# Opening of a hybrid encoder: modulation blocks moved off GpSimd, two projection units interleaved, eight unused matmuls added

## What was changed

- GpSimd computes no opening block. Block 2 goes to TensorE (`ada_direct_pe`), block 6 to DVE.
- DVE writes the result of an opening block into the block's own weights (`ada_part`), no longer into the two shared tiles, and no longer waits for TensorE there.
- Block 2 stands behind the sums of squares in TensorE's program, ahead of the rstd rows. DVE computes block 6 between block 5 and the two `w_lo` of the first units.
- Each of the four direct blocks gets two more matmuls, one ahead of each half: `ident` times 512 columns of `x_res`, in 32 bits, into a part of `psum_gemm` that nothing reads. The first one waits until all eight tiles of `x_res` are copied.
- Units 0 and 1 are interleaved: k-step k of unit 0, then k-step k - 2 of unit 1.

```diff
+PAIR_LAG = 2
-ADA_PE, ADA_POOL, ADA_DVE = (0, 1, 4), (2, 6), (3, 5, 7)
+ADA_PE, ADA_DVE = (0, 1, 2, 4), (3, 5, 6, 7)
...
+        def ada_part(b):
+            if b < ADA_START:
+                return ada_w0[:, b // 2, 0, (b % 2) * 256:(b % 2) * 256 + 256]
+            return ada_r[b % 2][:]
...
-                if k == KT - 1 and b >= 2:
+                if k == KT - 1 and b >= ADA_START + 2:
                     dve.wait_ge(s_red, b - 1)
...
-        def ada_pool(pool, b):
...
             sums_pe(pe, O[:, 0])
+            ada_direct_pe(pe, 2)
...
         def ada_direct_pe(pe, b):
             w = ada_src(pe, b)
+            if b == 0:
+                pe.wait_ge(s_xC, KT)
             for m in range(2):
+                pe.matmul(pG[:, 1, HALF:], ident[:], X[:, b, 0:HALF], start=True, stop=True)
                 for k in range(KT):
...
         def first_mods_dve(dve):
             ada_dve(dve, ADA_DVE[1])
+            ada_dve(dve, ADA_DVE[2])
             for u in range(2):
                 split_lo(dve, u)
-            ada_dve(dve, ADA_DVE[2])
+            ada_dve(dve, ADA_DVE[3])
...
-            unit(0, hook=normed(pe, 0))
-            for u in range(1, U_XS):
+            for q in range(2):
+                pe.wait_ge(s_lo, q + 1)
+                ev_in_wait(pe, q)
+            for k in range(KT + PAIR_LAG):
+                if k < KT:
+                    last = gemm_tile(pe, 0, pG[:, 0], rh=Hh, rl=Hl, k_wait=normed(pe, 0), ks=(k,))
+                    if k == KT - 1:
+                        last.then_inc(s_used, 1)
+                if k >= PAIR_LAG:
+                    last = gemm_tile(pe, 1, pG[:, 1], rh=Hh, rl=Hl, k_wait=hook_of(1), ks=(k - PAIR_LAG,))
+            last.then_inc(s_used, 1)
+            for u in range(2, U_XS):
```

More of the change, by code:

```diff
@@ L160, in build @@
         s_adaL, s_mods = [sem("ada_loaded0"), sem("ada_loaded1")], sem("mods_done")
-        s_adaP, s_adaV, s_apc, s_avc = (sem("ada_batch_pool"), sem("ada_batch_dve"), sem("ada_step_pool"),
-                                        sem("ada_step_dve"))
+        s_adaV, s_avc = sem("ada_batch_dve"), sem("ada_step_dve")
         s_red = sem("ada_part_summed")
@@ L464, in ada_owner @@
         def ada_owner(b):
-            if b in ADA_POOL:
-                return s_adaP, ADA_POOL.index(b) + 1
             if b < ADA_START:
@@ L493, in ada_dve @@
                 else:
-                    dve.scalar_tensor_tensor(ada_r[b % 2][:], w[:, k], c, w[:, 0], ALU.mult, ALU.add).then_inc(s_adaV, 1)
-        def ada_pool(pool, b):
[L497 to L510, removed]
+                    dve.scalar_tensor_tensor(ada_part(b), w[:, k], c, w[:, 0], ALU.mult, ALU.add).then_inc(s_adaV, 1)
         def ada_pe(pe, b):
@@ L520, in ada_pe @@
             for m in range(2):
-                last = pe.matmul(pM[:, 1, 512 + 2 * b + m:513 + 2 * b + m], ada_r[b % 2][:, m * P:(m + 1) * P],
+                last = pe.matmul(pM[:, 1, 512 + 2 * b + m:513 + 2 * b + m], ada_part(b)[:, m * P:(m + 1) * P],
                                  ones[:, 0:1], start=True, stop=True)
@@ L693, in setup_pool @@
             pool.dma_start(f_dram, frow[:]).then_inc(s_fs, 16)
-            pool.wait_ge(s_cs, 1)
-            for b in ADA_POOL:
-                ada_pool(pool, b)
             pool.wait_ge(s_small, 1)
@@ L773, in ada_first_pe @@
         def ada_first_pe(pe):
-            for b in range(2, ADA_START):
+            for b in range(3, ADA_START):
                 if b in ADA_PE:
```

## What the kernel has to compute

```
cs = silu(c)
for i in range(2):
    mod = cs @ w_ada[i] + b_ada[i]                      # 6 * 1024 values
    shift1, scale1, gate1, shift2, scale2, gate2 = split(mod, 6)
    hm = rmsnorm(x, norm_g[i, 0]) * (1 + scale1) + shift1
    out = even_mixer(hm, ...) if i % 2 == 0 else odd_mixer(hm, ...)   # starts with hm @ w_in
    x = x + gate1 * rmsnorm(out, norm_g[i, 1])
    hf = rmsnorm(x, norm_g[i, 2]) * (1 + scale2) + shift2
    x = x + gate2 * rmsnorm(conv_glu(hf, ...), norm_g[i, 3])
```

## The kernel as it stood

| what | value |
|---|---|
| median of 3 runs | 3082.02 us |
| profiled execution's own time | 3093.99 us |
| span in that profile | 3092.1 us |
| mean granted TensorE clock | 0.975 |
| TensorE busy | 2972.6 us, 96% |
| VectorE busy | 1702.5 us, 55% |
| ScalarE busy | 1023.8 us, 33% |
| GpSimd busy | 207.6 us, 7% |
| chain that ended last | TensorE 89%, VectorE 6%, ScalarE 2% |

### Its profile

One profiled execution on the slowest core, in us unless ns is written; L12 is line 12 of the kernel. 1 busy time (PEld: TensorE's weight loads), 2 busy tenths in 40 slices (PEclk: granted clock), 3 DMA queues, 4 the chain that ended last, 5 costly groups with the idle time before them and its releaser, 6 DMA issues.

```text
span 3092.1 us, 34121 instructions
## 1 busy us (share of the span) xinstructions
PE 2972.6 (96%) x13945; PEld 2356.9 (76%) x13945; DVE 1702.5 (55%) x1994; ACT 1023.8 (33%) x1503; POOL 207.6 (7%) x151
## 2 busy tenths in 40 slices
PE   6899999999999999999998999999799999999999
PEld 5567776767768788888866888788686878888887
DVE  7777866655583333333367766676637433343435
ACT  2213336513241121121245555556524311121212
POOL 3420011162000000000000000000000000000000
PEclk7899999999999999999999999999799999999999
DMA  6455465015211111111130111112121311111203
GB/s 205 138 184 164 157 204 210 29 58 206 67 34 48 48 48 48 47 49 46 55 123 26 34 45 50 41 41 65 38 95 41 123 32 44 48 61 34 68 28 136
DMA packets 261687, 248.61 MB, mean 80 GB/s; under 512 B 7022, under 2 KB 234831, under 8 KB 261519
## 3 DMA queue, kind: packets, MB, share of 16 engines
q1 hardware_dynamic: 248518, 194.00, 20.3%
q0 software_dynamic: 12000, 48.61, 4.2%
q10 hardware_dynamic: 1040, 4.19, 0.3%
HBM read 213.55 MB, written 41.09 MB: 82 GB/s over the span
## 4 chain that ended last, share of the span: by engine, by line
PE 89%; DVE 6%; ACT 2%; issue 1%; DMA 0%; POOL 0%; SPq 0%; ACTq 0%; DVEq 0%; POOLq 0%
PE psum_gemm L217 14%; PE psum_gemm L218 14%; PE psum_gemm L221 14%; PE psum_misc L1761 8%; PE psum_gemm L2108 7%; PE psum_misc L217 4%; PE psum_misc L218 4%; PE psum_misc L221 4%; PE psum_gemm L320 3%; PE psum_misc L2172 3%; PE psum_gemm L2193 3%; PE psum_gemm L2181 2%; PE psum_misc L828 1%; DVE ada_w L492 1%; PE psum_gemm L2194 1%
## 5 line engine op out<-in xcount | busy, mean ns | idle before, releaser
L217 PE MATMUL psum_gemm<-h_hi,w_hi 128*128 128x512 f32 x1968 | 782.4, 398 | 21.1 <-POOL h_lo L403 10.1
L218 PE MATMUL psum_gemm<-h_lo,w_hi 128*128 128x512 f32 x1968 | 769.5, 391 | 0.0
L221 PE MATMUL psum_gemm<-h_hi,w_lo 128*128 128x512 f32 x1968 | 608.8, 391 | 0.0
L217 PEld LDWEIGHTS psum_gemm<-h_hi,w_hi 128*128 128x128 f32 x1968 | 371.3, 189 | 120.9 <-issue 34.3
L221 PEld LDWEIGHTS psum_gemm<-h_hi,w_lo 128*128 128x128 f32 x1968 | 371.2, 189 | 78.3
L218 PEld LDWEIGHTS psum_gemm<-h_lo,w_hi 128*128 128x128 f32 x1968 | 371.5, 189 | 77.1 <-issue 2.9
L1825 ACT ACTIVATE w_hi<-w_raw 128x1024 fp32r<-128x1024 f32 x108 | 113.9, 1056 | 374.7 <-PE psum_gemm L221 184.7
L199 ACT ACTIVATE w_hi<-w_raw 128x1024 fp32r<-128x1024 f32 x79 | 83.2, 1055 | 444.2 <-PE psum_gemm L221 314.9
L1937 DVE TENSOR_SCALAR gate_act<-gate_in,params 128x1024 f32<-128x1024 f32 x44 | 35.8, 813 | 321.8 <-ACT gate_in L1872 321.5
L1872 ACT ACTIVATE gate_in<-psum_gemm 128x1024 f32<-128x1024 f32 x42 | 43.3, 1030 | 477.1 <-PE psum_gemm L221 477.1
L1761 PE MATMUL psum_misc<-down_w,ffn_act_hi 128*128 128x512 f32 x704 | 188.4, 389 | 2.5 <-DVE ffn_act_lo L1959 2.5
(11 more groups left out here) (350 smaller groups left out, 4873.0 us busy)
## 6 DMA issues: line engine op xcount, KB each, us to landing
w_raw<-in_f_w_up SPq DMA_DIRECT2D x88, 512.0 KB, 3.8
ada_w<-in_w_ada SPq DMA_DIRECT2D x40, 1024.0 KB, 5.4
w_raw<-in_f_w_down SPq DMA_DIRECT2D x44, 512.0 KB, 3.4
w_raw<-in_e_w_in SPq DMA_DIRECT2D x29, 512.0 KB, 6.5
w_raw<-in_o_w_qkv SPq DMA_DIRECT2D x24, 512.0 KB, 3.9
ada_w_first<-in_w_ada SPq DMA_DIRECT2D x4, 2048.0 KB, 19.8
w_raw<-in_e_w_out SPq DMA_DIRECT2D x16, 512.0 KB, 4.8
skew_scratch<-bias_scratch POOLq DMA_DIRECT2D x1, 7680.0 KB, 49.8
```

The lines of the kernel that those rows point to most:

```text
L217: pe.matmul(o, wh, rh[:, k, c], start=(k == 0), stop=False)
L218: pe.matmul(o, wh, rl[:, k, c], start=False, stop=False)
L221: last = pe.matmul(o, wl, rh[:, k, c], start=False, stop=(k == nk - 1))
```

## Timing with the edit

Change in run time: +0.19%.

| | runs | median us | lowest to highest |
|---|---|---|---|
| kernel before | 20 | 3084.27 | 3080.27 to 3095.70 |
| changed kernel | 20 | 3091.00 | 3086.00 to 3096.42 |

The ratio is 1.0019, 95% interval 1.0012 to 1.0027: the changed kernel is 5.9 us slower (3.7 to 8.3), just within the 0.2% that were called no change, though the interval reaches beyond it; the two medians differ by 6.7 us. Forecast were 3086 and +4 us on a median of 3082; the median of before rose by 2 us with more runs. Both kernels spread over 10 us and more, so single runs say little. The profiled execution of the changed kernel (3096.42) is also its slowest of 20, and that of before (3093.99) is near the slow end.

What follows compares the result with a forecast made beforehand. TensorE, busy 96% of the span, was taken as the bound, its opening setting `mods`. `mods` 7 us late less 3 by interleaving gave +4 on 3082, so 3086 us; own range 3080 to 3089, eight in ten 3072 to 3092.

Steps and rivals of the forecast that it cites:

- Block prices: Direct blocks on TensorE: one unused matmul plus 16 records take 2.6 us at full clock, 5.2 at half.
- The clock falls in the second round and doesn't come back by the unused matmuls: TensorE's opening: clock falls near 34.8; a lone unused matmul at half clock, 1.71 us, doesn't restore it.
- Blocks 0 and 1 end at 45.8: TensorE's first direct blocks: start at 30.2, two rounds at full clock (5.2 us), two at half (10.4).
- The sums 3.5, block 2 10.4, rows 3.5, one half of block 4 at full clock: TensorE from 45.8: these durations in us, with block 4 taking 7.8 and ending at 71.9.
- `mods` at 74.7, 7 late: Start of `mods` after TensorE's last reductions: 74.7 against 67.3, 7.4 us late, taken as 7.
- Interleaving -3.0: Units 0 and 1: waits for `h_lo` filled, unit 1 ends 3.0 us sooner, bounds 0 and 4.9.
- The sum +4: Whole kernel: `mods` 7 us late less 3 us from interleaving, giving 3086 on a median of 3082.
- the forecast's own range: Total time if the main forecast holds: 3080 to 3089 us, likeliest 3086, chance 0.60.
- the wide one: Total time with most of both clock rivals included: 3072 to 3092 us, eight in ten.
- a clock that never returns: Rival for the opening: clock falls at once, stays down before unit 0; +7 to +10 us, up to 3092; chance 0.17.
- The rival with a clock that stays up: Opening stays at full clock: `mods` at 59.7, with interleaving 10.6 us early, 3071.4 us; chance 0.17.
- Plus or minus 2 for the clock behind 138: Unaltered part after 138 us: clock falls come at other places, shifting the time by plus or minus 2 us.

Runs made afterwards that it cites:

- second profile: The changed kernel unaltered, profiled once more: 3092.8 us, `mods` at 74.33, handover to TensorE at 142.20.
- the double version: Changed kernel with two unused matmuls in place of each one, sixteen in all: ratio 1.0005 to the kernel before, `mods` at 65.99 in its first profile.
- the narrow ones: Changed kernel with its eight unused matmuls a quarter as wide, 128 columns: ratio 0.9992 to the kernel before, `mods` at 69.84.

## Afterwards

### Why the prediction was right

- *Block prices.* Forecast 1.71 + 3.47 us for a round at half clock; measured 5.12 (38.46 to 43.58). At full clock 2.64 (31.16 to 33.80) against 2.6. Right.
- *The clock falls in the second round and doesn't come back by the unused matmuls.* Right: 34.3. The Trainium skill's rule that the gate follows how busy the array has been and throttles after idleness (TensorE: Matmul & The Clock Gate, Part 1) does not agree with this trace if a queue without a gap is read as busyness: TensorE was busy 4.00 of 4.00 us from 34 to 38, at a mean clock of 0.54, and 4.00 of 4.00 from 38 to 42, at 0.50. (One reading of a row is off without consequence: a mean clock of 0.78 between 2328 and 2329 puts the earlier fall at 2328.6, not 2328.8.)
- *Blocks 0 and 1 end at 45.8.* Measured 48.7, the step that was mis-sized: 1.0 us is a later `x_res` (start 31.16, not 30.2, and 31.18 in the second profile), 1.9 the round that was counted at full clock and ran mostly at half (33.80 to 38.46, 4.7 us).
- *The sums 3.5, block 2 10.4, rows 3.5, one half of block 4 at full clock.* Measured 3.4, 10.2, 3.6 and 7.1 against 7.8. Right; the returned clock was a choice between two ends, though, and the runs show both: with the same instructions it came back for 3.4 us here and for 6.8 in the second profile, and in others not at all.
- *`mods` at 74.7, 7 late.* 76.4, and 74.3 in the second profile. Released by TensorE, not DVE, as said.
- *Interleaving -3.0.* -2.6, with no wait in the 16 interleaved steps and none for `w_lo` at unit 2. The clock took 4.7 us of matmuls to come back, not 4.05 (84.22 to 88.9), which is 0.3 of the difference. Right in the profile, unresolved in the times.
- *The sum +4.* +6.5 at the handover (+4.2 in the second profile), +5.9 by the ratio. The likeliest time, 3086, was 5 us low, 2.3 of it the low median of the first three runs of before. The measured 3091.0 lies above the forecast's own range, 3080 to 3089, and inside the wide one, 3072 to 3092, whose upper end was set for a clock that never returns, and that isn't what happened: so the mechanism is right, and the time held by 1 us. That the class was "same" is also partly luck, at 1.0019 with a border of 1.002. The rival with a clock that stays up was the farthest from the truth; the double version shows what it took for four rounds, and even then doing without is better.
- *Plus or minus 2 for the clock behind 138.* Too small for single executions: from the handover to the end the profiles took 2942 to 2954 us with work that is the same in all.
- *What was not foreseen:* how much the kernel without the unused matmuls gains by the rest of the change, -8.7 us. It was not priced, though the same terms give most of it: 2.8 us at `mods` (64.5 against 67.3) and 3 by the interleaving.

### What to carry to other kernels

A filler matmul (one whose result nobody reads) on the path has to win back its own time. Full clock saves 1.73 us on the 16 records of a round (3.47 against 1.74). One filler a round didn't hold it and cost 1.71 us at half clock; two held it for four rounds and cost 2 x 0.87 = 1.74 us, all that they saved. Put fillers only where the engine is idle, and look first at what releases the next instruction, since a faster engine may just wait: there they gave 0.3 us. When a helper engine's work slows its neighbour, count the receiving engine's path before moving it there: here the move alone was worth 6.5 us, and the fillers that came with it cost more. Measure the parts of a bundled change one by one.

### What was not expected of the hardware

- One program can have two groups of times some 10 us apart: with sixteen unused matmuls 3075.4 to 3081.9 and 3087.6 to 3093.7, with the clock down from 46.6 to 50.0 in one profile and from 45.6 to 66.1 in another. A median over such a kernel depends on how often each occurs.
- The clock came back behind 16 records of 128 columns at half speed (L271) in the changed kernel (68.4), the one without unused matmuls (53.1) and the one with the interleaving alone (56.5), and not with the narrow ones, in the kernel before, or without interleaving and unused ones. The instructions alone don't decide it: the interleaving stands behind `mods`, so the openings of the kernel before and of the interleaving alone are the same instructions, and so are those of the two kernels without unused matmuls. Why a given execution gets it was not settled.
- GpSimd's elementwise work cost VectorE 6.4 us in seven additions: 15.14 us beside it (15.01 with the interleaving alone) and 8.77 or 8.78 in the runs without it. It is not spread evenly: one addition took 4.64 us, the median 1.23. A block's six steps took 6.01 us beside it and 3.09 without.
